# Adding expert outputs to their tokens: a matrix of zeros and ones on PE for every pair, in place of a store and a gather

### Which function is being tuned?

```python
h = h + g1[:, None, :] * mix
u2 = modulate(h, norm2_g[l], sh2, sc2)
h = h + g2[:, None, :] * hier_moe(u2, ...)
...
def expert_block(args):
    xb, e = args                      # a block of rows that go to expert e
    hid = jax.nn.silu(xb @ w1[e]) * (xb @ w3[e])
    return hid @ w2[e]
...
# every token: the sum of its two experts' rows, each times its gate
```

### Which lines change?

The store, its zero row and the gather are gone, with the wait of the second block's first weights for them. After the routing PE spreads each token's row number and gate over all partitions (`dest_of`, `gate_of`). For every pair VectorE makes the gates of its rows (`row_gates`, multiplied in at `gated_out`) and a matrix of zeros and ones (`hots`); PE multiplies it by the pair's outputs (`sum_pair`, placed in the middle of the next pair's gate and up of expert 1), and VectorE adds the result to `h1_tok`. The last pair's sum stays in PSUM and is added at the end. GpSimd clears `xs` once ahead of the gathers.

```diff
-            def y_out(p, a):
-                act.wait_ge(y_done[a], p + 1)
-                for n in range(2):
-                    act.dma_start(y_rows[...], ysb[...]).then_inc(y_stored[a], 16)
...
+            def row_gates(p, a):
...
+                STT(out=gate_at[:], in0=dest_of[:], scalar=row_no[:, a:a + 1], in1=gate_of[:], op0=ALU.is_equal, op1=ALU.mult,
+                    accum_out=row_gate[:, a:a + 1]).then_inc(gate_found, 1)
...
+            def hots(p, rows_at):
...
+                for a in range(2):
+                    TS(hot_half[:, a, :], dest_of[:, 0:SEQ], row_no[:, 2 + a:3 + a], None, ALU.is_equal).then_inc(half_hot, 1)
+                for a in range(2):
+                    dve.wait_ge(half_hot, 2 * p + a + 1)
+                    STT(out=hot[:, a, :], in0=dest_of[:, SEQ:], scalar=row_no[:, 2 + a:3 + a], in1=hot_half[:, a, :],
+                        op0=ALU.is_equal, op1=ALU.add).then_inc(hot_rdy, 1)
+
+            def add_pair(p):
...
+                for r in range(NQB):
+                    dve.wait_ge(sum_full, NQB * p + r + 1)
+                    TT(halves(h1_tok, r), mid_banks(r), halves(h1_tok, r), ALU.add).then_inc(sum_kept, 1)
...
+            def pair_dve(p, last=False, beside=False):
+                hots(p - 1, p)
+                row_gates(p, 0)
                 hidden(p, 0)
...
+                hidden_turned(p - 1, 1)
+                gated_out(p - 1, 1)
...
+                add_pair(p - 1)
+                row_gates(p, 1)
+                next_rows(p)
                 hidden(p, 1)
...
-                dve.wait_ge(rows_back[r], 32)
-                step(STT(out=halves, in0=halves, scalar=gate12[:, r:r + 1], in1=sum_banks(r), op0=ALU.mult, op1=ALU.add))
-                STT(out=h, in0=y1, scalar=gate12[:, NQB + r:NQB + r + 1], in1=y0, op0=ALU.mult, op1=ALU.add).then_inc(h2_rdy, 1)
+                h = sum_banks(r)
+                if r < 2:
+                    dve.wait_ge(h_squared, r + 1)
+                else:
+                    TT(halves(h1_tok, r), h, halves(h1_tok, r), ALU.add).then_inc(h2_rdy, 1)
...
+            def sum_pair(p):
+                pe.wait_ge(hot_rdy, 2 * p + 2)
+                for a in range(2):
+                    pe.wait_ge(y_done[a], p + 1)
                 for r in range(NQB):
+                    if r >= 2:
+                        pe.wait_ge(sum_kept, NQB * p + r - 1)
+                    for a in range(2):
+                        for n in range(2):
+                            k = slice(n * MOE_ROWS, (n + 1) * MOE_ROWS)
+                            ins = pe.matmul(mid_banks(r)[:, n, :], hot[k, a, r * P:(r + 1) * P], ysb[k, a, :], start=(a == 0), stop=(a == 1))
+                    ins.then_inc(sum_full, 1)
+
+            def spread_out(cols):
+                for c in range(2 * NQB):
+                    ins = pe.matmul(ps[:, 5 + c // NQB, ...], cols[:, c:c + 1].broadcast_to((P, P)), ident, start=True, stop=True)
+                ins.then_inc(spread_in, 1)
...
+            def pair_pe(p, last=False, beside=False):
                 pe.wait_ge(xt_done, p + 1)
                 gate_up(p, 0)
...
+                down(p - 1, 1)
...
+                gate_up(p, 1, lambda: sum_pair(p - 1))
                 if not last:
+                    pe.wait_ge(sum_kept, NQB * p - 1)
                     turn_x(p + 1)
+                pe.wait_ge(sum_kept, NQB * p)
                 if not last:
                     down(p, 0)
```

More of the change, by code:

```diff
@@ L270, in build @@
         tixI = at("tixI", 157, [P, 2 * NQB], I32)
-        destI = at("destI", 157.125, [P, 2 * NQB], I32)
         tokI = at("tokI", 157.25, [P, NQB], I32)
@@ L287, in build @@
         ysb = at("ysb", 128, [P, 2, SEQ])
-        y_back = [at("y_back0", 0, [P, NQB, D]), at("y_back1", 132, [P, NQB, D])]
+        dest_of, gate_of = at("dest_of", 132, [P, 2 * SEQ]), at("gate_of", 136, [P, 2 * SEQ])
+        gate_at, hot_half = at("gate_at", 144, [P, 2 * SEQ]), at("hot_half", 148, [P, 2, SEQ])
+        v_squares = at("v_squares", 0, [P, NQB, D])
         v_tok = at("v_tok", 96, [P, NQB, D])
[L290 to L294, removed]
+        hot = at("hot", 140, [P, 2, SEQ])
+        row_no, row_gate = lam_prod[:, 0:4], lam_prod[:, 4:6]
         h1_tok = at("h1_tok", 16, [P, NQB, D])
@@ L340, in build @@
         u_rows = nc.dram_tensor("u_rows", (SEQ, D), F32, kind="Internal").ap()
-        y_rows = nc.dram_tensor("y_rows", (2 * MOE_ALL * MOE_ROWS + 1, D), F32, kind="Internal").ap()
         ps = ctx.enter_context(nc.psum_tensor("ps", [P, 8, SEQ], F32))
@@ L377, in build @@
         sil_done, hid_done, ht_full, ht_done = (sem(n) for n in ("sil_done", "hid_done", "ht_full", "ht_done"))
-        y_done, y_stored = [sem(f"y_done{a}") for a in range(2)], [sem(f"y_stored{a}") for a in range(2)]
-        rows_back = [sem(f"rows_back{r}") for r in range(NQB)]
+        y_done = [sem(f"y_done{a}") for a in range(2)]
+        h_squared = sem("h_squared")
         h1_turned, h1_kept, row_in, h2_rdy, v_mean, v_squared, v_scale, v_rdy, v_rest_rdy, v_turned, x_rdy = (sem(n) for n in (
             "h1_turned", "h1_kept", "row_in", "h2_rdy", "v_mean", "v_squared", "v_scale", "v_rdy", "v_rest_rdy", "v_turned", "x_rdy"))
-        zero_in, hot_made, hot_turned, hot_kept, sum_rdy = (sem(n) for n in ("zero_in", "hot_made", "hot_turned", "hot_kept", "sum_rdy"))
+        spread_in, spread_kept, gate_found, row_next = (sem(n) for n in ("spread_in", "spread_kept", "gate_found", "row_next"))
+        half_hot, hot_rdy, sum_full, sum_kept, sum_rdy = (sem(n) for n in ("half_hot", "hot_rdy", "sum_full", "sum_kept", "sum_rdy"))
         lam_in, lam_sum, lam_exp = (sem(n) for n in ("lam_in", "lam_sum", "lam_exp"))
@@ L738, in sum_banks, with halves, mid_banks @@
             return ps[:, first:second + 1:second - first, :]
+        def halves(t, r):
+            return t[:, r, :].rearrange("p (n d) -> p n d", n=2)
+        def mid_banks(r):
+            return ps[:, 0:2, :] if r % 2 == 0 else ps[:, 4:8:3, :]
         A_ATT = A_ROWS = RC + 2 * RC + KVC + 4 + 1 + 1 + RC + 1 + 2 * DC + HEADS + HEADS + 2 * NQB + HEADS
@@ L1528, in _ @@
                         sp.wait_ge(used2[0], 2 * MOE_PAIRS)
-                    if l == 0 and s == 2:
-                        for r in range(NQB):
-                            sp.wait_ge(rows_back[r], 32)
                     sp.wait_ge(w_used, g - SLOTS + 1)
@@ L1547, in _ @@
             pool.dma_start(table.rearrange("(p b) o -> p (b o)", p=P), none[:]).then_inc(table_clear, 16)
-            pool.memset(row_zero[:], 0.0).then_inc(pool_step, 1)
-            pool.wait_ge(pool_step, 2)
-            pool.dma_start(y_rows[0:1, :].rearrange("o (p j) -> (o p) j", p=P), row_zero[:]).then_inc(zero_in, 16)
             pool.dma_start(browS, brow).then_inc(brow_in, 16)
@@ L1561, in gather @@
                                         bounds_check=SEQ - 1, oob_is_err=False).then_inc(xs_in, 16)
+            pool.wait_ge(h1_rdy, DC)
+            pool.memset(xs[:], 0.0).then_inc(pool_step, 1)
+            pool.wait_ge(pool_step, 2)
             pool.wait_ge(ids1_rdy, 1)
@@ L1575, in _ @@
             pool.wait_ge(ids_in, 16)
[L1577 to L1588, removed]
             pool.dma_start(final_row[:], frow.partition_broadcast(P)).then_inc(row_in, 16)
@@ L1597, in _ @@
                     gather(p, ids[:, p:p + 1])
-                rows_in(MOE_ALL)
-            with pool.Else():
-                rows_in(MOE_PAIRS)
             pool.wait_ge(v_scale, 1)
@@ L1789, in silu @@
                 act.activation(sil[0:MOE_ROWS, :], ps[MOE_ROWS:P, 2 + a, :], ACT.Silu).then_inc(sil_done, 1)
-            def y_out(p, a):
-                act.wait_ge(y_done[a], p + 1)
-                for n in range(2):
-                    act.dma_start(y_rows[bass.ds((2 * p + a) * MOE_ROWS + 1, MOE_ROWS), n * SEQ:(n + 1) * SEQ],
-                                  ysb[n * MOE_ROWS:(n + 1) * MOE_ROWS, a, :]).then_inc(y_stored[a], 16)
             def pair_act(p, last=False):
                 silu(p, 0)
-                if not (isinstance(p, int) and p == 0):
-                    y_out(p - 1, 1)
                 silu(p, 1)
-                if not last:
-                    y_out(p, 0)
             for p in range(2):
                 pair_act(p)
-            with act.Fori(2, MOE_PAIRS - 2) as p:
+            with act.Fori(2, MOE_PAIRS - 1) as p:
                 pair_act(p)
-            pair_act(MOE_PAIRS - 2)
             act.wait_ge(route_rdy, 1)
@@ L1823, in square_h @@
             def square_h(r):
-                act.wait_ge(h2_rdy, r + 1)
-                act.activation(h_squares[:, r, :], h1_tok[:, r, :], ACT.Square, accum_out=h_sq[:, r:r + 1])
+                if r < 2:
+                    act.wait_ge(sum_rdy, r + 1)
+                    h = sum_banks(r)
+                else:
+                    act.wait_ge(h2_rdy, r - 1)
+                    h = halves(h1_tok, r)
```

(195 more changed lines are left out.)

### Where does the old version spend its time?

How to read it: one execution, slowest core, us unless ns; L and a number is a source line. 1 busy time by engine, 2 the same in 40 slices (tenths; PEclk the granted TensorE clock), 3 DMA queues, 4 the chain that set the end, 5 groups by cost and what they waited for, 6 DMA issues and landing times.

```text
span 3213.6 us, 33430 instructions
## 1 busy us (share of the span) xinstructions
PE 3028.8 (94%) x13340; PEld 2075.4 (65%) x13340; DVE 1459.0 (45%) x2527; ACT 985.9 (31%) x1399; POOL 972.3 (30%) x430
## 2 busy tenths in 40 slices
PE   7999999987777889999999999999999999999998
PEld 5777656732222257776755788887786765678886
DVE  4698856421111244545557522221645465742223
ACT  3653233200000044334353322123424444332212
POOL 3243104110000034323212544446442321344433
PEclk9999999999999999999999999999999999999999
DMA  6236212599999942121211222222121121122221
GB/s 256 79 121 247 104 53 92 206 393 426 426 426 426 422 156 76 66 79 53 87 45 53 79 93 104 92 96 98 63 79 66 63 82 40 66 79 98 100 92 53
DMA packets 70801, 460.58 MB, mean 143 GB/s; under 512 B 9646, under 2 KB 9934, under 8 KB 18432
## 3 DMA queue, kind: packets, MB, share of 16 engines
q1 hardware_dynamic: 60336, 436.31, 35.2%
q0 software_dynamic: 4944, 12.30, 1.1%
q10 hardware_dynamic: 5376, 9.97, 0.8%
HBM read 450.19 MB, written 12.08 MB: 144 GB/s over the span
## 4 chain that ended last, share of the span: by engine, by line
PE 77%; DMA 12%; DVE 7%; ACT 2%; issue 1%; SPq 0%; POOL 0%; DVEq 0%; ACTq 0%; POOLq 0%
PE ps L452 16%; PE ps L454 15%; PE ps L453 15%; DMA mring<-w 11%; PE ps L778 3%; PE ps L757 2%; PE ps L759 2%; PE ps L758 2%; PE ps L2412 2%; PE ps L441 2%; PE ps L945 2%; PE ps L2498 2%; PE ps L792 1%; PE ps L1051 1%; PE ps L1010 1%
## 5 line engine op out<-in xcount | busy, mean ns | idle before, releaser
L511 POOL TENSOR_TENSOR w_lo<-wring,w_hi 128x2048 fp32r<-128x2048 f32 (+1 forms) x282 | 845.3, 3015 | 1600.3 <-ACT w_hi L501 1600.2
L452 PE MATMUL ps<-x_hi,w_hi 128*128 128x512 f32 (+1 forms) x1480 | 587.2, 397 | 9.7 <-ACT ckv L1724 4.3
L454 PE MATMUL ps<-x_hi,w_lo 128*128 128x512 f32 (+1 forms) x1480 | 577.9, 390 | 0.0
L453 PE MATMUL ps<-xf_lo,w_hi 128*128 128x512 f32 x1080 | 421.8, 391 | 0.0
L501 ACT ACTIVATE w_hi<-wring 128x2048 fp32r<-128x2048 f32 x176 | 336.0, 1911 | 276.3 <-PE ps L452 249.4
L452 PEld LDWEIGHTS ps<-x_hi,w_hi 128*128 128x128 f32 (+1 forms) x1480 | 278.2, 188 | 81.2 <-issue 7.8
L454 PEld LDWEIGHTS ps<-x_hi,w_lo 128*128 128x128 f32 (+1 forms) x1480 | 278.2, 188 | 59.2
L2498 PE MATMUL ps<-mring,xT__97 128*64 128x512 f32 x512 | 240.6, 600 | 52.8 <-DMA mring<-w 46.8
L2499 PE MATMUL ps<-mring,xT__97 128*64 128x512 f32 x512 | 240.7, 601 | 0.0
L453 PEld LDWEIGHTS ps<-xf_lo,w_hi 128*128 128x128 f32 x1080 | 203.8, 189 | 41.6
L1426 DVE TENSOR_TENSOR g_f<-ps,g_f 128x512 f32<-128x512 f32 x44 | 30.4, 692 | 361.9 <-PE ps L454 350.0
(11 more groups left out here) (552 smaller groups left out, 5479.4 us busy)
## 6 DMA issues: line engine op xcount, KB each, us to landing
mring<-w SPq DMA_DIRECT2D x192, 1024.0 KB, 27.6
wring<-wlayers SPq DMA_DIRECT2D x148, 1024.0 KB, 4.7
wring<-wfirst SPq DMA_DIRECT2D x44, 1024.0 KB, 4.8
mods<-wrest SPq DMA_DIRECT2D x16, 1024.0 KB, 4.8
y_rows<-ysb ACTq DMA_DIRECT2D x60, 128.0 KB, 6.6
wmodS<-wmod SPq DMA_DIRECT2D x3, 2048.0 KB, 17.7
rp<-rpb POOLq DMA_DIRECT2D x16, 192.0 KB, 2.7
hT<-xT SPq DMA_DIRECT2D x1, 2048.0 KB, 8.9
```

The lines of the kernel that those rows point to most:

```text
L452: said(pe.matmul(bank, wh[:, 0:m], hi[:, k, :], start=(k == 0), stop=False))
L453: pe.matmul(bank, wh[:, 0:m], lo[:, k, :], start=False, stop=False)
L454: ins = pe.matmul(bank, wl[:, 0:m], hi[:, k, :], start=False, stop=(k == nk - 1))
L511: ins = pool.tensor_tensor(w_lo[:, home(slot), o:o + n], wring[:, home(slot), o:o + n], w_hi[:, q % HI_SLOTS, o:o + n].bitcast(F32), ALU.s ...
```

### What were the times without the change?

| What | Value |
|---|---|
| Time, median of 3 (range) | 3213.43 us (3212.62 to 3213.49) |
| Profiled execution, time; span | 3215.44 us; 3213.6 us |
| Busy in the span: PE, DVE, ACT, POOL | 94%, 45%, 31%, 30% |
| Chain that ended last: PE; DMA; DVE | 77%; 12%; 7% |
| DMA, 750 to 1000 us | 426 GB/s, granted clock 1.00 |
| Weight parts `mring<-w` | 192 of 1024 KB, 27.6 us from issue to landing |
| Stores `y_rows<-ysb` | 60 of 128 KB, 6.6 us to landing |
| A turn of h1 (L2551, four matmuls) | 0.66 us, two turns in each half of pairs 0 and 1 |

### What was expected?

Weights bound the expert stage before, PE after; +15 us for thirteen pairs, +13 for the first two, +8 for the last, about 10 less at the end: net +26 to +30, predicted 3240 us, range 3224 to 3256.

### What happened to the run time?

The kernel now needs 1.4% more time.

The changed kernel takes 3262.68 us (median of 4, 3256.48 to 3264.08) against 3213.46 us, a ratio of 1.0144 with a 95% interval of 1.0129 to 1.0158: about 49 us slower. The forecast was slower, 3240 us; the size was off by almost half, and the time lies above the range.

The account below looks back on a forecast made before the run.

Parts of the forecast that it names:

- The freed DMA time is worth nothing: Expert stage: without stores weights could arrive every 30.4 us or so, but PE at 32.6 us a pair becomes the bound.
- VectorE's work mostly falls under PE's: Each pair: VectorE gets about 9 us more (four adds, gates, hot rows), mostly falling under PE's work by its place.
- A sum costs 6.9 us on PE: Each pair: 32 added matmul records cost PE about 6.9 to 7.4 us, from 16 old records in 3.71 us.
- Thirteen pairs at +1.2 us, +15 us: Thirteen pairs of the expert loop, bound by weights before and PE after, each 1.2 us longer, +15 us together.
- The first two pairs +13 us: First two pairs, already PE's: the spreads, one sum and h1 turns that wait for each other add 13 us.
- The last pair +8 us: Last pair, already bound by PE: the sum of the pair before adds 8 us.
- The end gives back 10 us: After the last output: no wait for gathered rows, one or two VectorE passes a block instead of three, about 10 us less.
- The opposite case: PE hides sums in stalls, weights still bind: thirteen pairs save 1 us each, end 10, about 3190 us; faster given 0.07.

Follow-up runs that it names:

- The removal alone: The kernel before without its 60 stores of the outputs, the eight end gathers kept but fetching the row of zeros: 3193.02 us, 0.9933 of the kernel before.

### Why the direction was right and the size was wrong

The forecast was about 27 us slower, and 49 us were measured. The mechanism was the one foretold, and the sizes of its terms were too low. The main cause: the change moves the bound of a pair from the weights to PE. Each pair gets a sum of 32 matmul records, 7.06 us on PE by the trace; PE needs 26.1 us a pair without it and runs its program in order, so a pair takes 33.2 us, where the weights had allowed 31.6 us with the stores and allow 30.2 us without them. With every product of the sums made twice a pair took 40.1 us and the kernel 3373.4 us; with half of each sum left out 30.8 us and 3224.0 us. More or fewer records of PE move the time in both directions.

Point by point:

- *The freed DMA time is worth nothing.* Right for this kernel, and for the reason given. The removal alone, in the old kernel, was worth 24 us (3193.0 against 3216.7 us on the same chip). With the sums on PE none of it in the loop remains: weight parts land 9.0 us after their issue instead of 27.6 us, and no wait of PE for weights stands in the middle of the loop.
- *VectorE's work mostly falls under PE's.* Right in the loop; in the first two pairs and the last, PE does wait for VectorE (below). With the adds cut to 8 columns and the search for the gates to 16, VectorE's busy time between 760 and 1080 us fell from 139.5 to 78.5 us, a pair took the same 33.19 us, and the kernel 3258.5 us. The matrix of zeros and ones was still made in full there; PE shows no wait for it in the loop.
- *A sum costs 6.9 us on PE.* Nearly right: 7.06 us. Two 64-row matmuls, on the lower and the upper half of the array, ran beside each other. The Trainium skill says in "TensorE: Matmul & The Clock Gate", Part 3 on packing small matmuls, that matmuls on different groups of rows run at the same time; the trace agrees: 32 records took 7.06 us, where 32 of the 0.43 us from one record to the next in a row would be 13.8 us.
- *Thirteen pairs at +1.2 us, +15 us.* This is the term that failed most: pairs 2 to 14 took 27.1 us more. Both paces behind it were off. The old pace was taken as 31.6 us a pair, read in the steady stretch, and put on all thirteen. But the first of them ran faster, with 26.7 and 29.9 us between their gathers (in the first of these PE waited for no weights), and the thirteen took 406.65 us with a pause of 3.6 us at the end: 31.0 us each without the pause. The new pace was put 0.6 us too low, at 32.6 us. To get PE's own need, the prediction took an early pair and subtracted four turns of h1, which only the first two pairs have, at their full 0.66 us. In the trace the next matmul starts 0.5 to 0.6 us after a turn, so PE's own need is 26.1 us, not 25.7 us; the sum was 0.16 us longer than the 6.9 us used. 33.19 less 31.0 us is +2.2 us a pair, nearly twice the forecast. The +1.2 us was also not what its own figures give: 32.6 less 31.6 us is 1.0 us.
- *The first two pairs +13 us.* They took 18.4 us more. The two spreads (1.95 us and 2.05 us) and one sum (7.1 us) are there as forecast, which left some 2 us for the h1 turns that wait for each other. What was priced too low is this waiting: the pause of PE between two h1 turns in a row grew from 1.51 to 3.73 us, the half clock behind it cost about 1.7 us (below), and PE's other waits for h1 and the turned hidden rows, which VectorE copies, were some 3.5 us longer. The trace names nothing for the 3.73 us; but PE's second turn starts at 648.95 us, as VectorE's copy of the first ends (648.22 + 0.67 us), and VectorE made the copy of the spread row numbers ahead of it. With every product made twice, the same pause took 3.58 us and is put down to that copy of h1.
- *The last pair +8 us.* +10.6 us: the sum of the pair before (7.1 us); 1.6 us of waiting for the turned hidden rows, ahead of which VectorE makes the matrix for the last pair; and again a stretch at half clock (about 1.7 us).
- *The end gives back 10 us.* Right: 9.4 us. No gather is waited for there, and VectorE makes fewer passes; how the 9.4 us divide between the two was not measured.
- The second block took 3.4 us longer, 2056.5 against 2053.1 us, with the same program. That is no cost of the change: the kernel with VectorE's adds and gates cut has the changed program too and took 2051.4 us there.

The opposite case, PE hiding the sums in its stalls while the weights still bind, did not come. The old loop left PE 5.5 us a pair (31.6 less 26.1 us), less than a sum, so its stalls for weights are used up and gone; the two stalls for the turned hidden rows are still there, 1.32 and 1.56 us, because the sum stands elsewhere in PE's order.

### What carries over to other kernels?

Work moved from DMA to an engine with idle time was free here only up to that idle time. Take the engine's own need from a stretch in which nothing else held it (here 26 us of a 31.6 us pair), add the new work in full (7 us), and compare the sum with the other bound as it will be after the removal: 33 against 30 us, so the engine sets the pace. What the change costs is that new pace less the old kernel's own, and the old one has to be taken over the very pairs that it is put on: 31.0 us for these thirteen, not the 31.6 us of the steady stretch. An error of one microsecond a pair was a quarter of this result.

### What did the runs show of the hardware?

A float32 matmul over 512 columns is two records 0.43 us apart at a granted clock of 1.00, so 0.86 us. Rounded ones (fp32r) over the same columns start 0.23 us apart (1399.67, 1399.90 and 1400.13 us of the changed kernel). The Trainium skill, "FP8 and Floating Point Precision", TensorE Precision Notes, gives four passes for true float32; 0.86 against 0.23 us, 3.7 times, is close to that.

Some short pauses of PE were followed by the lower of its two clock levels (1.2 GHz in place of 2.4). In the changed kernel, behind the pause of 3.73 us in pair 0, with VectorE's copies ahead of it; the last line is the stretch from 649.50 to 653.40 us, with a granted clock of 0.56:

```profile
646.48 1.23 DVE L2171 COPY dest_of<-ps 128x1024 f32<-128x1024 f32 x1 [4.97 <-remote]
...
648.22 0.67 DVE L2232 COPY h_tok<-ps 128x512 f32<-128x512 f32 x1
...
648.95 0.66 PE L2590 MATMUL ps<-cs,hT 128*128 128x128 f32 x4 [3.73 <-issue]
...
650.22 1.06 PE L2528 MATMUL ps<-mring,xT__96 128*64 128x512 f32 x1
...
651.08 1.06 PE L2528 MATMUL ps<-mring,xT__96 128*64 128x512 f32 x1
...
649.50:653.40 3.90, 3.90 (x11) 1.17 (x12) 0.69 (x1) 0.00 (x0) 0.00 (x0) 0.56 1.10 130
```

The records start 0.85 us apart instead of 0.43 us, for about 3.9 us, which cost about 1.7 us. The same followed the pause of 2.09 us ahead of the last pair at 1140.70 us. Longer pauses were not always followed by it: after 3.59 us in the old kernel, ahead of the last pair too, the records at 1096.63 and 1097.08 us stand 0.45 us apart, and with half of each sum left out the pause between the h1 turns took 2.27 us and the granted clock behind it was 1.00. Which pauses lower the clock could not be told from these traces.
